# First layer: the four blocks of the modulation's second section between the projections' blocks

### Which function is being tuned?

```python
sh1, sc1, gt1, sh2, sc2, gt2 = split(silu(cond) @ w_mod[l] + b_mod[l], 6)
h = rmsnorm(x, g_mix[l]) * (1 + sc1) + sh1
(aq, ak, av), (mq, mk, mv, ig, lf), og = project(h, w_in[l], ...)
att = attention(aq, ak, av)              # latent tokens also see cached keys
h_ml = mlstm_bidir(mq, mk, mv, ig, lf, ...)
x = x + gt1 * mixer_out(att, h_ml, og, g_mh[l], w_out[l])
h = rmsnorm(x, g_ffn[l]) * (1 + sc2) + sh2
x = x + gt2 * moe(h, w_router, b_router, w_gate[l], w_up[l], w_down[l])   # 16 experts
```

### What does the change do?

In the first layer, the four blocks of section 1 are read between the projections and not in the mixing stage. TensorE takes block 0 after `mk` and the gates, blocks 1 and 2 after `mq`, block 3 after `mv`, and the section's transposes straight behind block 3. The loads stand in the same order: one block of the modulation after `mk`, two after `mq`, one after `mv`. The plans of slots and of PSUM banks (`weight_plan`, `bank_plan`) follow. ScalarE's copy of the row moves from the mixing stage to between the copies of `mv` and of `aq`, VectorE's `modulation_columns` to between the copies of `mq` and that of the scan's columns. In the mixing stage the four blocks of section 2 remain, at `filling(0)`, at the second place of `filling(1, 2)`, at `filling(4)` and at `filling(5)`. The second layer stays as it was.

```diff
 def later_sections(l):
-    return ([(l, 1)] if l == 0 else []) + [(l, 2), (l + 1, 0) if l + 1 < DEPTH else (l, 3)]
+    return [(l, 2), (l + 1, 0) if l + 1 < DEPTH else (l, 3)]
+
+
+BETWEEN = {"mk": (0,), "mq": (1, 2), "mv": (3,)}
...
         put(("gates", l), 4)
+        if l == 0:
+            put(("modrow", l, 1), 7)
+            put(("modcol", l, 1), 7)
...
-        for g in list(PROJ)[1:]:
-            put((g, l))
+        for g in PROJ:
+            if g != "mk":
+                put((g, l))
+            if l == 0:
+                for i in BETWEEN.get(g, ()):
+                    put(("mod", l, 1, i))
...
                             load_section(*sec, 2, 3)
+                    if l == 0:
+                        if g in BETWEEN:
+                            load_section(l, 1, *BETWEEN[g])
...
                 gates()
+                if l == 0:
+                    section_rows(l, 1, 0)
                 project_turned("mq", (0,))
                 gate_rows()
                 project_turned("mq", (1,))
+                if l == 0:
+                    section_rows(l, 1, 1, 2)
                 project("mv")
+                if l == 0:
+                    section_rows(l, 1, 3)
+                    section_columns(l, 1)
                 project("aq")
...
                     for n in which:
-                        if l == 0:
-                            section_rows(l, 1 + n // 4, n % 4)
-                        elif n in (0, 4):
+                        if l == 0 and n in (0, 2, 4, 5):
+                            section_rows(l, 2, (0, 2, 4, 5).index(n))
+                        elif l > 0 and n in (0, 4):
                             section_rows(l, 2, n // 4)
...
                     cross_scores(i)
-                if l == 0:
-                    section_columns(l, 1)
...
+                if l == 0:
+                    section_row(l, 1)
                 for b in range(NB):
                     key = (("aq", b), l)
...
-                if l == 0:
-                    section_row(l, 1)
                 for h in range(MH):
                     key = (("num", 0, h), l)
...
+                if l == 0:
+                    modulation_columns(l, 1)
                 key = ("scanT", l)
...
                 score_peaks(0, 1, 2)
-                if l == 0:
-                    modulation_columns(l, 1)
```

### What did one profiled run look like?

One profiled execution on the slowest core, in us unless ns is written; L12 is line 12 of the kernel. 1 busy time (PEld: TensorE's weight loads), 2 busy tenths in 40 slices (PEclk: granted clock), 3 DMA queues, 4 the chain that ended last, 5 costly groups with the idle time before them and its releaser, 6 DMA issues.

```text
span 806.1 us, 10995 instructions
## 1 busy us (share of the span) xinstructions
PE 769.5 (95%) x4739; PEld 403.0 (50%) x4739; DVE 262.9 (33%) x509; ACT 161.5 (20%) x354; POOL 54.8 (7%) x65
## 2 busy tenths in 40 slices
PE   4799999999999999999889999999999999999997
PEld 2265556785534443444333746688753443444423
DVE  0204185615413232132231303882343233122323
ACT  3210115402312011120021111261151200202001
POOL 0040060101100000000000002400010000000000
PEclk9999999999999999999999999999999999999999
DMA  8998449999999999999999974419969999999993
GB/s 349 388 356 349 197 180 406 384 418 366 404 410 428 425 420 423 425 420 423 422 410 399 389 267 159 162 33 369 401 238 402 426 426 420 423 424 420 425 422 155
DMA packets 49858, 289.42 MB, mean 359 GB/s; under 512 B 3400, under 2 KB 5760, under 8 KB 23696
## 3 DMA queue, kind: packets, MB, share of 16 engines
q1 hardware_dynamic: 48080, 285.30, 87.6%
q0 software_dynamic: 1488, 3.31, 1.3%
q10 hardware_dynamic: 240, 0.08, 0.0%
HBM read 286.31 MB, written 2.37 MB: 358 GB/s over the span
## 4 chain that ended last, share of the span: by engine, by line
PE 83%; DMA 11%; DVE 2%; ACT 2%; SPq 2%; issue 0%; ACTq 0%; DVEq 0%
PE ps L1078 25%; PE ps L740 16%; PE ps L1108 12%; DMA ring<-in_w_in 7%; PE ps L994 7%; PE ps L1062 4%; DMA ring<-in_w_e_down 4%; PE ps L752 4%; PE ps L634 3%; PE ps L1123 2%; PE ps L870 1%; PE ps L1090 1%; ACT lists L1297 1%; SPq L579 1%; PE ps L895 1%; PE ps L696 1%
## 5 line engine op out<-in xcount | busy, mean ns | idle before, releaser
L1078 PE MATMUL ps<-ring,xe 128*64 128x512 f32 x688 | 151.6, 594 | 3.8 <-DMA ring<-in_w_e_up 3.8
L740 PE MATMUL ps<-ring,hT 128*128 128x512 f32 (+1 forms) x320 | 128.7, 563 | 4.5 <-DMA ring<-in_w_in 4.5
L1078 PEld LDWEIGHTS ps<-ring,xe 128*64 128x64 f32 x688 | 48.6, 137 | 104.8 <-issue 100.2
L740 PEld LDWEIGHTS ps<-ring,hT 128*128 128x128 f32 x320 | 61.6, 194 | 68.9 <-issue 60.4
L1108 PE MATMUL ps<-ring,ex 128*32 128x512 f32 x736 | 92.2, 594 | 0.2 <-DMA ring<-in_w_e_down 0.2
L1921 DVE COPY ye<-ps 64x512 f32<-64x512 f32 (+1 forms) x28 | 19.3, 689 | 162.5 <-PE ps L1108 162.3
L994 PE MATMUL ps<-hT,ring 128*128 128x256 f32 x256 | 57.1, 381 | 0.0
L1905 DVE RECIPROCAL ex<-ex 128x512 f32<-128x512 f32 x16 | 53.6, 3353 | 0.6
L1108 PEld LDWEIGHTS ps<-ring,ex 128*32 128x32 f32 x736 | 26.0, 110 | 52.3 <-issue 49.3
L994 PEld LDWEIGHTS ps<-hT,ring 128*128 128x128 f32 x256 | 48.0, 190 | 7.2 <-issue 0.8
L634 PE MATMUL ps<-ring,cT 128*32 128x512 f32 (+1 forms) x448 | 45.9, 536 | 3.6 <-DMA ring<-in_w_mod 3.6
(11 more groups left out here) (263 smaller groups left out, 743.1 us busy)
## 6 DMA issues: line engine op xcount, KB each, us to landing
ring<-in_w_mod SPq DMA_DIRECT2D x24, 2048.0 KB, 12.6
ring<-in_w_e_up SPq DMA_DIRECT2D x23, 2048.0 KB, 18.9
ring<-in_w_e_gate SPq DMA_DIRECT2D x20, 2048.0 KB, 22.1
ring<-in_w_e_down SPq DMA_DIRECT2D x19, 2048.0 KB, 22.1
ring<-in_w_in SPq DMA_DIRECT2D x10, 2048.0 KB, 23.2
beside<-in_w_e_gate SPq DMA_DIRECT2D x8, 2048.0 KB, 22.5
beside<-in_w_e_down SPq DMA_DIRECT2D x7, 2048.0 KB, 20.6
beside<-in_w_e_up SPq DMA_DIRECT2D x5, 2048.0 KB, 18.9
```

The costliest lines, as they stand in the source:

```text
L740: mm = pe.matmul(bank[:, 0:width], hT[:, k, b * P:(b + 1) * P], w[:, k, :], start=(k == 0), stop=(k == KD - 1))
L1078: mm = pe.matmul(bank[PLACES * j:PLACES * j + PLACES, :], xe[:, k, c:c + PLACES], w[:, j, i, :], start=(k == 0), stop=(k == KD - 1))
```

### What were the times without the change?

| | |
|---|---|
| median of 3 runs | 811.25 us (808.03, 811.25, 811.69) |
| profiled execution | 807.96 us, its span 806.1 us |
| TensorE matmuls busy | 769.5 us, 95% of the span |
| VectorE, ScalarE, GpSimd busy | 262.9, 161.5, 54.8 us |
| HBM read | 286.31 MB, 358 GB/s over the span |
| the chain that ended last | PE 83%, DMA 11%, DVE 2%, ACT 2% |

### Did it help?

New time over old: 1.0054, so slower.

The changed kernel takes 812.72 us (median of 20 runs, 809.93 to 816.92) against 808.84 for the kernel before (20 runs, 805.57 to 815.68): ratio 1.0054, 95% interval 1.0038 to 1.0069, or 4.4 us more by the ratio (3.1 to 5.6), 3.9 between the medians. The profiled execution took 811.96 us, its span 810.2, which is 4.1 us longer than the one before. The forecast was a change within 0.5% with +1.4 us as its sum. The kernel is slower by 0.54%; its interval reaches to both sides of 0.5%, but it leaves out zero and the sum of +1.4.

A forecast was written before the change was run, and what follows sets the result against it. TensorE was taken as the bound, its matmuls busy 769.5 of 806.1 us. Terms 0 + 0.81 + 0.57 + 0 gave +1.4 us: 809.3 from the profiled execution, 812.6 from the median, middle 811.0; range 805.5 to 816.5.

The forecast's parts named there:

- part 1: First layer's projections: four pieces (7.1 us) and the transposes only move there from the mixing stage; sum 0.
- part 4: Loads among the first layer's projections: no weight block late, narrowest margin 3 us for `mq`; cost 0, bounds 0 and 2.
- Part 2: Behind block 3, the moved transposes wait for ScalarE's row copy: +0.81 us, bounds 0.3 and 0.9.
- Part 3: First layer's mixing stage, four pieces fewer: a wait of +0.57 us at L970, stage 36.2 us.
- Part 5: Stream before the experts' loads: earlier transfers reach no place where TensorE waits; gain 0, `over` issued at worst 11.9 us after output projection's start.
- the head start: Rival at the experts' end: earlier loads fill slots and remove waits, -5.6 us, 805.4 against the median; chance 0.09.
- the waits stay: End of the first layer's experts and second layer's `mk`: waits of 2.1, 0.5 and 2.5 us remain.
- lost cover: Rival in the mixing stage: all 7.1 us of removed pieces return as waits, +7.9 us, 819; chance 0.06.
- late `mq`: Rival at 51.2 us: TensorE waits for `mq`'s weights, +5.4 us, 816.6; chance 0.03.

The follow-up runs named there:

- gates_and_mv: Changed kernel with the gates behind block 0 and `mv` loaded ahead of blocks 1 and 2: ratio 1.0032 to the kernel before, 810.83 us.
- tables_late: Kernel before with only GpSimd's start of its small tables put off, until ScalarE's last part of hT: ratio 1.0047, 811.66 us.
- small_rows: Changed kernel, same load order, each block of the section loaded in four transfers of 512 columns (2 KB rows): ratio 1.0028 to the kernel before, 809.94 us.
- cover_back: Changed kernel with the transposes behind `aq` and section 2's pieces at `filling` 0, 4, 5 and 6: ratio 1.0030 to the kernel before, 812.09 us.
- all_three: Changed kernel with GpSimd's tables started earlier, transposes behind `aq`, section 2's pieces at `filling` 0, 4, 5, 6: ratio 1.0004 to the kernel before, 809.29 us.
- changed_again: The changed kernel, unaltered, run again in a later series: ratio 1.0086 to the kernel before, 814.26 us.
- loads_alone: Kernel before, TensorE's order untouched, with only block 0 loaded behind `mk` and block 1 behind `mq`: ratio 1.0295, 831.09 us.

### Why was the prediction wrong?

**The step that failed** is in part 1, "after the change `mk` and the gates still end at 49.4", with part 4 behind it. Part 4 went through SyncE's blocks one by one, set the bytes of GpSimd's tables against the stream, and left out that the tables are transfers for which TensorE waits as well. They stand in no queue that the change moves; their issue times did not change. Their landing did, by 2.3 us in the median of the four and by some 3 us for the last one, because blocks with longer rows were under way beside them, and the kernel before had no margin there. The gates start at 51.51 us where the prediction had 48.3 and no wait. The row that would have told it is the weight load's wait of 0.8 us for `gbc`, which the matmuls' own waits don't show. Priced: 2.0 us of wait and 1.6 us behind it, at slow clock, in this trace; 2.1 to 3.6 us by three kernels without it or with less of it, in another series; 3.4 us by gates_and_mv, in one series; 3.9 us by tables_late for its longer wait.

The time of 812.72 us lies within the stated 805.5 to 816.5. That is the range's width and no merit: the kernel before, at 808.84, lies in it too. It was built on a median of three runs, 811.25, which 20 runs put 2.4 us lower.

The Trainium skill, DMA: Bandwidth & Descriptors, Queues, rings and completion order, says that an engine goes round its queues packet by packet and finishes a packet before it changes. By that rule long packets in one queue slow a small transfer in another, and the counts of the two traces and small_rows agree: packets of 7.6 KB in place of 1.9 KB, landing 8.0 us in place of 5.7. That the rows' length does it is shown by small_rows; how one engine passes from queue to queue no run here shows.

**Part 1, the pieces**: 1.85 us each wherever they stand, as forecast, except for block 0, which ran at slow clock behind the wait. **Part 2, the transposes' wait**: 0.81 forecast, 0.81 measured. **Part 3, the mixing stage**: 36.2 forecast, 36.4 measured; 0.57 at L988 as read from the second layer, none at L974. cover_back takes both waits away; what they cost it cannot tell. **Part 4**: no weight block was late behind the gates, `mq`'s included; the zero held for the blocks and failed for the tables. **Part 5, the head start**: idle stream before the experts, no gain in all_three; the `over` slot's transfer went out at 177.04 us, 11.2 after the output projection's start, within the 11.9 allowed. The waits at the end of the experts fell from 5.1 to 3.8 us in the changed kernel's trace, but moved both ways in others, so the step "the waits stay" was too rigid, with no systematic gain to show for it. The Trainium skill's advice to interleave regimes (Perfetto Trace Analysis, Optimization Strategy) is not borne out here: all_three has it without the three waits, at 1.0004. **The rivals**: lost cover did not happen, late `mq` did not happen; the transfer that was late was among the smallest. Two sizes in the rivals are slightly off: 811.25 - 5.6 is 805.7, not 805.4, and a slow half of `mk` costs 1.7 us (8.83 against 7.13), not 1.9.

### What carries over to other kernels?

Before loads are reordered, list every transfer on which the critical engine waits, those of other queues too, with landing time and margin; a wait that shows only at the weight load, 0.8 us here, can mean that the margin is used up. In this kernel a block with long rows delayed the small transfers beside it more than one of the same bytes in short rows (8.0 against 5.7 us), so start tables that are wanted soon early enough for it, or cut the rows. And ask first whether the bound engine idles in the stage that is to be relieved: here it never did, and all_three ended where the kernel before stands, however idle the weight stream was.

### What was not expected of the hardware?

Blocks of the same 2 MB in rows of 8 KB instead of 2 KB made the transfers of the gates' biases, a few 4-byte entries each, land 8.0 us after issue, not 5.7, and cut GpSimd's packets in 8 us from 368 to 268, while SyncE's own queue moved more, 2.71 MB against 2.24.

A wait of 2.0 us at the gates was followed by 0.61 of the clock in the changed kernel, and so were one of 2.1 us in changed_again (0.61) and one of 3.7 us in loads_alone (0.62). In cover_back one of 1.9 us and in tables_late one of 3.6 us left it full (1.07 us for the gates in both). And in twelve of thirteen traces exactly one of two places ran at slow clock, either L647 at 27 us or the second layer's `mk`; only cover_back had both. A third place, `akv` in the first layer, took 22.59 us and not 20.91 in four traces, two of them with the changed order of TensorE and two with the old one. What decides between them was not tried.
